# A hybrid decoder layer on eight cores: cross-attention through products of its weights, and feed-forward weights converted in DRAM

**Profiler page.** The page is one execution under the profiler, slowest core; times in us unless marked ns, Lnnn a source line. Parts: engine busy times, 40 slices in busy tenths (PEclk is TensorE's granted clock), DMA queues, the critical chain, the costliest instruction groups (busy, mean ns, idle before and its releaser), DMA issues.

```text
span 1321.0 us, 22393 instructions; the slowest of 8 cores (1314.1 to 1321.0 us)
## 1 busy us (share of the span) xinstructions
PE 1155.7 (87%) x8529; PEld 827.4 (63%) x8529; DVE 741.2 (56%) x991; ACT 737.6 (56%) x1069; POOL 89.6 (7%) x129
## 2 busy tenths in 40 slices
PE   3677799989989787768799997989999999999996
PEld 1232344444444334457678786868888888888885
DVE  2789888988999877686565654213131321323131
ACT  3766678877878656786567675323323342323322
POOL 1001011111121210000000101000000000000000
PEclk9779889999999998889899998989999999999998
DMA  9455557425550512279669797941010101101000
GB/s 283 112 100 132 109 99 126 80 49 119 105 96 1 96 32 49 32 143 161 128 115 174 117 175 117 166 82 65 1 65 1 65 9 57 48 18 65 1 33 33
DMA packets 18505, 114.29 MB, mean 87 GB/s; under 512 B 2272, under 2 KB 2656, under 8 KB 11616
## 3 DMA queue, kind: packets, MB, share of 16 engines
q0 software_dynamic: 10944, 62.66, 30.4%
q1 hardware_dynamic: 7456, 50.19, 11.7%
HBM read 133.56 MB, written 33.55 MB: 127 GB/s over the span
## 4 chain that ended last, share of the span: by engine, by line
PE 54%; ACT 17%; DVE 13%; issue 11%; DMA 4%; POOL 1%; ACTq 0%; DVEq 0%; SPq 0%; POOLq 0%
ACT mem L987 15%; PE pmem L961 12%; PE pmem L946 10%; PE pmem L943 10%; PE pmem L585 6%; DVE mem L1389 5%; DVE mem L1381 4%; DMA mem<-w_down 3%; PE pmem L579 3%; PE pmem L696 3%; PE pmem L855 2%; ACT L987 2%; DVE mem L1466 2%; PE pmem L546 1%; DVE mem L1385 1%
## 5 line engine op out<-in xcount | busy, mean ns | idle before, releaser
L987 ACT ACTIVATE mem<-pmem 128x512 f32<-128x512 f32 (+7 forms) x258 | 186.0, 744 | 378.5 <-PE pmem L946 194.2
L1389 DVE SCALAR_TENSOR_TENSOR mem<-mem 128x512 f32<-128x512 f32 (+4 forms) x472 | 315.6, 736 | 144.4 <-ACT mem L987 137.4
L987 ACT ACTIVATE mem<-mem 128x512 f32<-128x512 f32 (+7 forms) x310 | 300.0, 1009 | 48.0 <-DVE mem L1389 22.7
L987 ACT ACTIVATE mem<-pmem,mem 128x256 f32<-128x256 f32 (+1 forms) x352 | 176.3, 578 | 92.4 <-PE pmem L606 41.1
L1381 DVE TENSOR_TENSOR mem<-mem,pmem 128x512 bf16<-128x512 f32 (+1 forms) x96 | 69.5, 730 | 242.4 <-ACT mem L987 242.0
L1381 DVE TENSOR_TENSOR mem<-mem 128x1024 f32<-128x1024 f32 (+3 forms) x85 | 140.3, 1667 | 84.6 <-ACT mem L987 83.0
L946 PE MATMUL pmem<-mem 128*128 128x256 bf16 x1408 | 182.5, 273 | 0.0
L943 PE MATMUL pmem<-mem 128*128 128x256 bf16 x1408 | 182.5, 273 | 0.0
L585 PE MATMUL pmem<-mem 128*128 128x512 bf16 x640 | 157.9, 404 | 18.1 <-DVE mem L1381 18.1
L961 PE MATMUL pmem<-mem 128*128 128x256 bf16 x1408 | 158.9, 275 | 6.4 <-DMA mem<-w_down 6.4
L961 PEld LDWEIGHTS pmem<-mem 128*128 128x128 bf16 x1408 | 138.9, 99 | 23.9 <-issue 6.6
(11 more groups left out here) (82 smaller groups left out, 796.1 us busy)
## 6 DMA issues: line engine op xcount, KB each, us to landing
h1d<-mem POOLq DMA_DIRECT2D x16, 1024.0 KB, 9.2
mem<-h1d SPq DMA_DIRECT2D x16, 1024.0 KB, 5.9
mem<-xs POOLq DMA_DIRECT2D x13, 1024.0 KB, 11.3
outp<-mem SPq DMA_DIRECT2D x16, 512.0 KB, 2.6
mem<-xs SPq DMA_DIRECT2D x6, 1024.0 KB, 20.6
mem<-w_uvg SPq DMA_DIRECT2D x3, 2048.0 KB, 13.3
mem<-w_gate POOLq DMA_DIRECT2D x8, 704.0 KB, 18.1
mem<-w_up POOLq DMA_DIRECT2D x8, 704.0 KB, 18.3
```

What stands on the lines that cost most here:

```text
L987: return e.activation(out=out, in_=in_, func=func, **kw)
L1389: return e.scalar_tensor_tensor(out=out, in0=a, scalar=s, in1=b, op0=op0, op1=op1)
```

**Starting point.**

- time, median of 3 runs: 1322.26 us (1322.1 to 1324.79)
- profiled execution, span of the slowest core: 1321.0 us (the eight cores: 1314.1 to 1321.0)
- granted TensorE clock, mean of each core: 0.948 to 0.953
- TensorE busy: 1155.7 us, 87%
- VectorE busy, ScalarE busy: 741.2 us, 737.6 us (56% each)
- chain of waits that ended last, by engine: PE 54%, ACT 17%, DVE 13%, issue 11%, DMA 4%
- scan stage, about: 0 to 600 us
- attention tiles, about: 643 to 825 us
- feed-forward tiles, about: 825 to 1321 us

**Task.**

```python
def mem_cross_attention(h, m, w_q, w_kv, w_o):      # 4 heads of 256, 256 memory tokens
    q = (h @ w_q).reshape(B, S, X_HEADS, X_HEAD_DIM)
    k, v = jnp.split(m @ w_kv, 2, axis=-1)
    ...
    scores = jnp.einsum('bshd,bmhd->bhsm', q, k) * (X_HEAD_DIM ** -0.5)
    p = jax.nn.softmax(scores, axis=-1)
    o = jnp.einsum('bhsm,bmhd->bshd', p, v).reshape(B, S, X_HEADS * X_HEAD_DIM)
    return o @ w_o

def swiglu(h, w_gate, w_up, w_down):
    return (jax.nn.silu(h @ w_gate) * (h @ w_up)) @ w_down

    # one layer
    h = h + rms_norm(token_mixer(rms_norm(h, n_pre_mix), ...), n_post_mix)
    h = h + rms_norm(mem_cross_attention(rms_norm(h, n_pre_x), rms_norm(mem, n_mem), w_q, w_kv, w_o), n_post_x)
    h = h + rms_norm(swiglu(rms_norm(h, n_pre_ffn), w_gate, w_up, w_down), n_post_ffn)
```

**Patch.** Ahead of the attention tiles, two products are formed once for each head: of the query weights with the keys (`m_score`, held in `smat`, with the norm's gain and, by the keys, the factor 1/16), and of the values with the output weights (`n_value`, written over the rows of `w_o`). An attention tile then consists of scores, transposes and output projection. Its input is not normed: it is cast to bf16, and the norm factor of each token, now on a partition, goes into the exponential as its scale and into the negated maximum. The residual sum of the attention is formed in SBUF by VectorE and stored, in place of an accumulating DMA. The order of the units, the eviction of the transposes (ScalarE before, VectorE after) and several buffers change. The feed-forward weights are cast from float32 to bf16 into DRAM tensors by twenty DMAs of GpSimd's queue in the scan stage and read from there.

```diff
+    wgb_d = nc.dram_tensor("wgb", [2, 128, KC * DFF // 2], BF16).ap()
+    wub_d = nc.dram_tensor("wub", [2, 128, KC * DFF // 2], BF16).ap()
+    wdb_d = nc.dram_tensor("wdb", [2, 128, FH * D], BF16).ap()
...
+            if t == N_PRE:
+                lun += [("N", n, 0) for n in range(4)]
...
-        lun += [("Y", n, u) for n in range(4, NMT) for u in range(2)]
+        lun += [("Y", 4, 0), ("Y", 4, 1), ("Y", 5, 0), ("Y", 5, 1), ("M", 0, 0), ("M", 1, 0), ("Y", 6, 0), ("M", 2, 0),
+                ("M", 3, 0), ("Y", 6, 1), ("M", 4, 0), ("M", 5, 0), ("Y", 7, 0), ("N", 4, 0), ("N", 5, 0), ("Y", 7, 1),
+                ("M", 6, 0), ("M", 7, 0), ("N", 6, 0), ("N", 7, 0)]
...
-        units = [("Q", 0, 0), ("Q", 0, 1), ("S", 0, 0), ("S", 0, 1)]
+        units = [("S", 0, 0), ("S", 0, 1)]
         for i in range(NMT):
             if i + 1 < NMT:
-                units.append(("Q", i + 1, 0))
+                units.append(("S", i + 1, 0))
             units.append(("T", i, 0))
             if i + 1 < NMT:
-                units.append(("Q", i + 1, 1))
-            units += [("V", i, 0), ("V", i, 1), ("O", i, 0)]
-            if i + 1 < NMT:
-                units += [("S", i + 1, 0), ("S", i + 1, 1)]
-            units.append(("O", i, 1))
+                units.append(("S", i + 1, 1))
+            units += [("O", i, 0), ("O", i, 1)]
...
+            def precast(t):
+                for dst, src in pieces[2 * (t - 4):2 * (t - 3)]:
+                    e.dma_start(out=dst, in_=src).then_inc(c_pre, 16)
...
+                if 4 <= t < 14:
+                    precast(t)
...
+            for n in range(4):
+                dst, src = (wgH, wgb_d) if n % 2 == 0 else (wuH, wub_d)
+                for k in range(0, KC, 2):
+                    e.dma_start(out=flat(dst[n // 2][:, k:k + 2, :]),
+                                in_=src[n // 2][:, k * half:(k + 2) * half]).then_inc(f_w[n], 16)
+            e.wait_ge(a_mm, upos[("S", NMT - 1, 1)] + 1)
+            e.dma_start(out=flat(wd[:, 0:FH, :]), in_=wdb_d[0]).then_inc(f_w[4], 16)
...
+                for jj in range(4):          # m_score: TensorE, 8 units
+                    for dd in range(2):
+                        ins = e.matmul(p[:, jj * 256:(jj + 1) * 256], lhsT=w_q[:, 2 * h + dd, (4 * q + jj) * 128:(4 * q + jj + 1) * 128],
+                                       rhs=kT[:, 2 * h + dd, :], start=(dd == 0), stop=(dd == 1))
...
+                for hf in range(2):          # n_value: TensorE, 8 units
+                    for dd in range(2):
+                        ins = e.matmul(p[:, hf * 512:(hf + 1) * 512], lhsT=vT[:, 2 * h + dd, mc * 128:(mc + 1) * 128],
+                                       rhs=w_o[:, 2 * h + dd, hf * 512:(hf + 1) * 512], start=(dd == 0), stop=(dd == 1))
...
+            def a_tstat(i):
+                for b in range(2):
+                    for k in range(KC):
+                        ins = e.matmul(ps[6][:, b:b + 1], lhsT=sqa[:, k, b * 128:(b + 1) * 128], rhs=ones1024[:, 0:1],
+                                       start=(k == 0), stop=(k == KC - 1))
...
             def a_scores(i, b):
                 p = a_unit("S", i, b)
-                for h in range(4):
-                    for dd in range(2):
-                        ins = e.matmul(p[:, h * 256:(h + 1) * 256], lhsT=qT[i % 2][:, 2 * h + dd, b * 128:(b + 1) * 128],
-                                       rhs=kT[:, 2 * h + dd, :], start=(dd == 0), stop=(dd == 1))
+                for g in range(2):
+                    for k in range(KC):
+                        ins = e.matmul(p[:, g * 512:(g + 1) * 512].rearrange("p (h m) -> p h m", h=2),
+                                       lhsT=xn[i % 2][:, k, b * 128:(b + 1) * 128],
+                                       rhs=smat.rearrange("p (h k) m -> p h k m", h=4)[:, 2 * g:2 * g + 2, k, :],
+                                       start=(k == 0), stop=(k == KC - 1))
...
                 for h in range(4):          # a_exp: ScalarE
                     ins = A(pf[:, h * 256:(h + 1) * 256], p[:, h * 256:(h + 1) * 256], AF.Exp,
+                            scale=rst[:, 2 * (i % 2) + b:2 * (i % 2) + b + 1],
                             bias=nmx[:, 4 * b + h:4 * b + h + 1], accum_out=ssum[:, 4 * b + h:4 * b + h + 1])
...
+            def a_cast(i):
+                e.tensor_copy(out=flat(xn[i % 2]), in_=flat(xq[i % 4])).then_inc(a_xn, 1)
...
+            def a_res(i, hf):
+                y, x = yga[i % 2][:, 4 * hf:4 * hf + 4, :], xq[i % 4][:, 4 * hf:4 * hf + 4, :]
+                TT(y, y, r, ALU.mult).then_inc(a_pm, 1)
+                TT(x, x, y, ALU.add).then_inc(a_h2, 1)
```

More of the change, by code:

```diff
@@ L126, in build_program @@
         ar.off += 2048
[L127 removed]
+        smat = ar.at(ar.off, [4 * KC, NM], BF16)
+        ar.off += 4096
         aw_off = ar.off
@@ L132, in build_program @@
         aw_end = ar.off
-        oT = ar.alloc([KC, NM], BF16)
+        xn1 = ar.alloc([KC, NM], BF16)
         yg0 = ar.alloc([KC, NM], F32)
         kT = kvt[:, 0:2048].rearrange("p (a b) -> p a b", a=8)
-        vv = kvt[:, 2048:4096].rearrange("p (a b) -> p a b", a=2)
+        vT = kvt[:, 2048:4096].rearrange("p (a b) -> p a b", a=8)
+        xq = xa[0:3] + [ar.at(aw_end - 8192, [KC, NM], F32)]
+        xn = [xn0, xn1]
         assert ar.off <= TOTAL
         wd = ar.at(wd_off, [FC, D], BF16)
-        fsg = [ar.at(aw_end - 2048, [2, NF], F32), ar.at(F_BASE + 4 * KC * half * 2 + 2 * KC * NM * 4, [2, NF], F32)]
+        fsg = [ar.at(A_BASE + 2 * KC * NM * 4 + 2048 * r, [2, NF], F32) for r in range(2)]
         yga = [yg0, xa[3]]
-        h2t, fxn, fsqp, fsq, fyg, frstd = [xa[0], xa[1]], [xn0, oT], qT[1], sqa, yg0, rsa
+        h2t, fxn, fsqp, fsq, fyg, frstd = [xa[0], xa[1]], xn, sqp, sqa, yg0, rsa
         fact = ar.at(fact_off, [FC, NF], BF16)
         assert wd_off + FC * D * 2 <= aw_end - 2048 and fact_off + FC * NF * 2 <= wd_off - 2048 - 128
-        nmx, ssum, rcp = small[:, 0:8], small[:, 8:16], small[:, 16:24]
+        nmx, ssum, rcp, rst = small[:, 0:8], small[:, 8:16], small[:, 16:24], small[:, 24:28]
         pair = [pmem[:, 1024 * r:1024 * (r + 1)] for r in range(3)]
@@ L259, in build_program @@
         o_ev, o_ps, o_pl, o_pr, o_pm = sem("o_ev"), sem("o_ps"), sem("o_pl"), sem("o_pr"), sem("o_pm")
-        a_x = [sem(f"a_x{i}") for i in range(3)]
-        h2s = [sem(f"h2s{i}") for i in range(2)]
+        a_x = [sem(f"a_x{i}") for i in range(4)]
+        h2s = [sem(f"h2s{i}") for i in range(4)]
         a_sq, a_st, a_ln, a_rs, a_xn = sem("a_sq"), sem("a_st"), sem("a_ln"), sem("a_rs"), sem("a_xn")
         a_pst, a_pln, a_prs = sem("a_pst"), sem("a_pln"), sem("a_prs")
-        a_mm, a_ev, a_mx, a_nm, a_o = sem("a_mm"), sem("a_ev"), sem("a_mx"), sem("a_nm"), sem("a_o")
+        a_mm, a_se, a_te, a_oe, a_mr, a_mx, a_nm = (sem("a_mm"), sem("a_se"), sem("a_te"), sem("a_oe"), sem("a_mr"),
+                                                    sem("a_mx"), sem("a_nm"))
         f_pm = sem("f_pm")
-        a_rc, a_pm = sem("a_rc"), sem("a_pm")
+        a_rc, a_pm, a_h2 = sem("a_rc"), sem("a_pm"), sem("a_h2")
+        m_ev, n_ev, c_pre = sem("m_ev"), sem("n_ev"), sem("c_pre")
         f_w = [sem(f"f_w{i}") for i in range(6)]
@@ L389, in sync_prog @@
             e.wait_ge(l_gp, 2 * (NS - N_PRE))
-            for i in range(NMT):
+            for i in range(4):
                 if i == 2:
@@ L393, in sync_prog @@
                     e.wait_ge(o_yr, NS - N_PRE)
-                if i >= 3:
-                    e.wait_ge(a_xn, KC * (i - 2))
+                if i == 3:
+                    e.wait_ge(l_u, len(lun))
                 e.wait_ge(h1s[i % 3], 16 * (i // 3 + 1))
[L397 to L401, removed]
+                e.dma_start(out=flat(xq[i]), in_=h1d[i]).then_inc(a_x[i], 16)
+            for i in range(NMT):
+                e.wait_ge(a_h2, 2 * i + 2)
+                e.dma_start(out=h1d[i], in_=flat(xq[i % 4])).then_inc(h2s[i % 4], 16)
+                if i < 4:
+                    e.wait_ge(h2s[i % 4], 16)
+                    e.wait_ge(h1s[(i + 4) % 3], 16 * ((i + 4) // 3 + 1))
+                    e.dma_start(out=flat(xq[i % 4]), in_=h1d[i + 4]).then_inc(a_x[i % 4], 16)
+                elif i < 6:
+                    e.wait_ge(h2s[i % 4], 32)
+                    e.dma_start(out=flat(h2t[i - 4]), in_=h1d[i - 4]).then_inc(f_x[i - 4], 16)
             for t in range(NFT):
@@ L456, in xg_tile @@
                 e.dma_start(out=flat(xg[j % 2]), in_=xs_d[OWN0 // NF + j]).then_inc(g_x[j % 2], 16)
+            pieces = []
+            for n in range(4):
+                src, dst = (w_gate_d, wgb_d) if n % 2 == 0 else (w_up_d, wub_d)
+                pieces += [(dst[n // 2][:, k * half:(k + 2) * half], src[n // 2][:, k * half:(k + 2) * half])
+                           for k in range(0, KC, 2)]
+            for hf in range(2):
+                pieces += [(wdb_d[hf][:, c0:c1], w_down_d[hf][:, c0:c1]) for c0, c1 in ((0, 6 * D), (6 * D, FH * D))]
+            def precast(t):
```

(193 more changed lines are left out.)

154 lines of the change are left out of this document (59 added, 95 removed).

**After the run.** Run time went up by 1.2%.

The changed kernel takes 1340.43 us (median of four runs, lowest 1337.59) against 1323.53 us before; the ratio is 1.0123, 95% interval 1.0108 to 1.0139. It is slower by about 16 us, clear of the noise but under 2%. The forecast was 1286 us, range 1264 to 1308: the direction was wrong.

What follows compares the result with a forecast made beforehand. TensorE was taken to set the pace in the attention stage. From 1322 us: attention minus 39, forming products plus 5, down-weight wait minus 6, converting transfers plus 4, giving 1286 us, range 1264 to 1308.

Steps and rivals of the forecast that it cites:

- The step that failed: Scan stage: twenty casting transfers join the input tiles' queue; tiles asked for almost one period early, mostly hidden, plus 4 us.
- The way to the other side: Added transfers fill DMA engines, ten input tiles each 5 us or more late, attention period 21 us: 1330 us; slower 0.08.
- Forming the products: Ahead of attention: 14 us of matmuls, 7 given back by the first tile, evictions add waits; plus 5 us in all.
- The attention tiles: Attention stage: 4.6 us less per tile, 37 us over eight, about 2 more from a vanished idle wait; minus 39 us.
- The feed-forward stage: Start of feed-forward: down weights read as bf16 without a cast come in time, ending a 6.4 us wait; minus 6 us.

**Why the prediction was wrong.**

**Main cause.** The converting transfers of the feed-forward weights come in the scan stage, three times together with other large loads, and each time an input tile issued among them reaches SBUF 38 to 42 us after its issue instead of some 11. VectorE waited 50.5 us for three tiles and the scan stage became 45.4 us longer. Added alone to the kernel before, the conversion made it 27 us slower (1348.6 against 1321.3 us, the fastest runs of each). With the same twenty transfers moved out of the passes of the loop that load the first two gating tiles, the value weights and the output weights, the waits fell to 0.4 us and the changed kernel to 1302.0 us, 19 us faster than before.

Of the 55 us between the forecast change (36 us less) and the measured one (18.6 us more, by spans) 41 come from the scan stage and 16 from forming the products; the feed-forward stage gave 3 back, and the attention stage came out as forecast, by two errors that cancel.

**The step that failed** is the conversion's: "so most of it is hidden; I take plus 4 us". It set two figures against each other, a mean DMA share of one half over the whole stage and an issue "almost one period" of 32 us early. The first is a mean: the DMA share before was 0.84 from 190 to 220 us against 0.25 from 250 to 280, and an input tile, 11.3 us at the median, took up to 20.1 us to land. The second is too large for the tiles that came late. In the kernel before, two tiles were issued (GpSimd's queue) and then squared (VectorE) as follows:

```profile
121.25 0.70 POOL L420 DMA_DIRECT2D mem<-xs  x1 [7.44 <-PE pmem L585]
...
141.26 2.28 DVE L1381 TENSOR_TENSOR mem<-mem 128x4096 bf16<-128x4096 bf16 x1
```

```profile
185.50 0.70 POOL L420 DMA_DIRECT2D mem<-xs  x1 [2.91 <-PE pmem L585]
...
207.37 2.29 DVE L1381 TENSOR_TENSOR mem<-mem 128x4096 bf16<-128x4096 bf16 x1
```

They had 20.0 and 21.9 us to land. After the change the same two had 20.5 and 21.9 us and took 41.5 and 42.2; the third had 29.1 and took 37.8. The differences are the three waits. Added alone, the conversion moved the start of the last scan by 35.5 us, where plus 4 us had been taken. The passes in which the change issues a pair of transfers are not alike, either: near 115 us two pairs, two gating tiles and an input tile are issued within 11 us, near 197 us a pair joins the load of the value weights, and a pair at 399.8 us is followed by a load of output weights and the third late tile. Where a pair met no weight load, at 265, 298, 332 and 366 us, no input tile was waited for. The way to the other side that the prediction named was the right mechanism (late input tiles), but with ten tiles 5 us late instead of three that were 9 to 21 us late.

The Trainium skill, page "Trainium Kernel Development and Optimization", section Key Constraints, says that transfers issued from the SP, ACT and POOL queues all run on the same 16 DMA engines and interleave. The trace agrees: in the stretch from 130 to 160 us, with transfers of both queues under way, GpSimd's queue takes 60.2% and SyncE's 38.9% of the time of the 16 engines.

**Forming the products** was forecast at 14 us of matmuls, 7 of them given back by the first tile's vanished query projection, "plus 5 us in all". That sum did not cover its own terms, 7 us and the waits, and the 7 us given back are counted twice: the saving of eight attention tiles holds the first tile's query projection already. Up to the first attention tile the stretch grew by 20.7 us; with the products left out (on top of the moved conversion) it shrank by 22.9 us. Twelve of the sixteen matmul units lie there, 0.87 us each or 10.5 us, so another 10 to 12 us are waits, which had been taken as near nothing: TensorE's units of the score product alone waited 7.5 us for ScalarE. Two PSUM pairs go round among these units, their evictions (1.66 us on VectorE, 1.0 us on ScalarE) and those of the output projection.

**The attention tiles** were forecast at minus 39 us, and measured are minus 38.4; that is luck. The undisturbed tile takes 16.06 us where 17.4 was forecast. Of the 22.02 us before, TensorE's matmuls were busy for 20.43, and in the 16.06 us after for all 16.06: 4.4 us a tile are work that went, close to the forecast 4.6, and 1.6 us a tile are waits that went, where the prediction had 2 us for all eight tiles. The difference of the two periods would be 48 us over eight tiles; 11.6 us came back as a wait that the prediction did not have. The residual sum is now formed in the tile's own buffer, stored, and only then is the next input loaded there; store and load took 8.2 and 5.8 us, and TensorE waited 6.7 us for ScalarE's squares of that input. That these two transfers lie on the path is read from the chain of waits; it agrees with the changed kernel run without the conversion, in which they took 12.5 and 13.4 us and TensorE waited 34.5 us. A kernel with one more buffer was not tried.

**The feed-forward stage** was forecast at minus 6 us from the wait for the down weights; it is 9.1 us shorter. With the conversion taken out of the changed kernel it took 495.7 us, with the conversion alone added to the kernel before 487.2: the term is right in kind, a little small, and the conversion pays for it. Besides the wait of 6.4 us, the granted clock in the first 50 us of the stage was 0.95 before and 1.00 after.

What the conversion buys is thus more than these 9 us: without it the burst of casting loads made the new attention 24.6 us longer (179.4 against 154.8 us). Part of that is the burst, since the kernel before issued them two at a time; this was not separated.

**What to carry to other kernels.**

Before a transfer is put into a stage because its DMA engines are half idle, list what else is issued in each pass, and compare the time to land of the next needed tile at its worst, not at its median, with the shortest time until one is asked for (20 us here, not the period of 32). A conversion that is not urgent belongs in passes with no other weight load, or behind the last tile of the stream: here the same bytes cost 36 us more in one place than in the other (1337.6 against 1302.0 us, the fastest runs). When a residual moves from an accumulating DMA into the buffer of its input, the store and the next load come in series; whether the number of buffers covers both is a term of the sum.

**What the runs showed of the hardware.**

Casting transfers occupy the DMA engines longer for the bytes that they write than plain ones. First the changed kernel's attention stage, where the weights are read as bf16 and the residual is stored plainly, then that of the kernel before, where the weights are cast and the residual is accumulated by DMA (columns after the stretch: busy time of each engine, granted clock, DMA share, GB/s):

```profile
705.00:852.00 147.00, 126.18 (x1023) 89.35 (x1020) 94.44 (x160) 94.08 (x241) 9.61 (x17) 0.95 0.54 198
```

```profile
643.00:825.00 182.00, 159.00 (x1444) 137.17 (x1445) 100.53 (x190) 116.97 (x261) 16.25 (x25) 0.96 0.79 138
```

198 GB/s at a share of 0.54 against 138 GB/s at 0.79: per busy engine a factor of 2.1 (198/0.54 over 138/0.79). The changed kernel without the conversion shows the cast by itself, as it stores the residual plainly too. There GpSimd's queue brought in 11.54 MB of gate and up weights, cast, in 83.6% of the time of the 16 engines from 672 to 760 us, or 157 GB/s; in the changed kernel it brought in 11.54 MB, uncast, in 84.0% of their time from 712 to 750 us, or 361 GB/s, a factor of 2.3. The profile counts what is written: a load of 128 x 2816 elements stands there with 704 KB, its size in bf16, while the float32 source has twice that. What the accumulation costs was not separated.

A matmul of 512 columns whose moving operand is two blocks of 256 columns, 4 KB apart, ran at the rate of one with its columns in a row: 0.216 us each at full clock in the changed kernel's scores (16 from 745.02 to 748.47 us), against 0.215 us in the product of values and output weights, whose 512 columns are contiguous (4 from 695.43 to 696.29 us).
